# Page numbers read eight at a time on the transfer queue, and one set of weights in 4 transfers

**Trace summary.** How to read it: one execution, slowest core, us unless ns; L and a number is a source line. 1 busy time by engine, 2 the same in 40 slices (tenths; PEclk the granted TensorE clock), 3 DMA queues, 4 the chain that set the end, 5 groups by cost and what they waited for, 6 DMA issues and landing times. The chain is left out here.

```text
span 2154.2 us, 39204 instructions
## 1 busy us (share of the span) xinstructions
PE 1968.3 (91%) x15341; PEld 1837.7 (85%) x15341; DVE 1139.9 (53%) x1929; ACT 831.0 (39%) x1813; POOL 688.5 (32%) x470
## 2 busy tenths in 40 slices
PE   6999799887879999999999987997968899999998
PEld 6999457886679999999999974686956899999998
DVE  3688754335344555455538876542353545555554
ACT  4593354432433222223147834643323341313130
POOL 2345344220023333333323652433100333333431
PEclk8999899997999999999999998998969899999999
DMA  4321411213522222222222132121054222222221
GB/s 150 97 64 40 141 48 31 84 43 118 153 57 85 79 79 86 91 79 79 79 81 80 61 112 66 47 69 49 28 159 116 79 79 79 90 88 79 79 80 63
DMA packets 201029, 175.84 MB, mean 82 GB/s; under 512 B 11740, under 2 KB 198414, under 8 KB 200718
## 3 DMA queue, kind: packets, MB, share of 16 engines
q1 hardware_dynamic: 197378, 170.16, 25.8%
q10 hardware_dynamic: 3468, 3.17, 0.5%
HBM read 162.67 MB, written 10.62 MB: 80 GB/s over the span
## 5 line engine op out<-in xcount | busy, mean ns | idle before, releaser
L419 POOL TENSOR_TENSOR WX<-RAW,WX 128x2048 fp32r<-128x2048 f32 (+2 forms) x48 | 222.7, 4639 | 623.6 <-ACT WX L415 623.6
L2326 DVE TENSOR_TENSOR sq<-sq 128x288 f32<-128x288 f32 x128 | 157.1, 1232 | 196.6 <-ACT sq L2295 196.6
L419 POOL TENSOR_TENSOR m_wl<-RAW,m_wh 128x2048 fp32r<-128x2048 f32 x36 | 166.5, 4625 | 284.9 <-ACT m_wh L415 284.9
L431 PE MATMUL bank<-UH,m_wl 128*128 128x288 f32 x640 | 188.6, 295 | 0.0
L430 PE MATMUL bank<-UL,m_wh 128*128 128x288 f32 x640 | 188.5, 295 | 0.0
L429 PE MATMUL bank<-UH,m_wh 128*128 128x288 f32 x640 | 188.4, 294 | 0.0
L431 PE MATMUL bank<-UH,WX 128*128 128x288 f32 x576 | 169.8, 295 | 0.0
L430 PE MATMUL bank<-UL,WX 128*128 128x288 f32 x576 | 169.6, 294 | 0.0
L429 PE MATMUL bank<-UH,WX 128*128 128x288 f32 x576 | 169.5, 294 | 0.0
L415 ACT ACTIVATE WX<-RAW 128x2048 fp32r<-128x2048 f32 (+1 forms) x48 | 92.0, 1916 | 173.4 <-PE bank L431 150.8
L2348 DVE TENSOR_TENSOR XT<-XT,OT 128x288 f32<-128x288 f32 x128 | 156.3, 1221 | 4.4
(11 more groups left out here) (388 smaller groups left out, 6009.4 us busy)
## 6 DMA issues: line engine op xcount, KB each, us to landing
RAW<-in_w_up SPq DMA_DIRECT2D x32, 1024.0 KB, 5.3
RAW<-in_w_down SPq DMA_DIRECT2D x32, 1024.0 KB, 5.0
RAW<-in_w_in SPq DMA_DIRECT2D x20, 1024.0 KB, 5.2
R<-in_cache_nsa_kv SPq DMA_DIRECT2D x128, 64.0 KB
HT<-in_cache_nsa_kv SPq DMA_DIRECT2D x128, 64.0 KB, 2.5
RAW<-in_w_in SPq DMA_DIRECT2D x6, 1056.0 KB, 5.1
R2s<-in_cache_nsa_kv SPq DMA_DIRECT2D x48, 128.0 KB, 2.8
out<-R SPq DMA_DIRECT2D x10, 512.0 KB, 5.3
```

Source lines behind the costliest of these rows:

```text
L419: eng.tensor_tensor(S.granule(S.wl, i, w)[:, chunks], S.granule(S.raw, i, w)[:, chunks], S.granule(S.wh, i, w)[:, chunks].bitcast(F32), AL ...
L431: ins = pe.matmul(out, wl[:, c, cols], ah[:, c, n], start=False, stop=(c == KC - 1))
L2326: dve.tensor_tensor(relu[n % 4], relu[n % 4], relu[n % 4], ALU.mult).then_inc(sem("relu_squared"), 1)
```

**Starting point.**

- timed executions: 2158.94, 2159.93, 2161.5 us; median 2159.93
- profiled execution: 2156.12 us, span 2154.2 us
- PE busy: 1968.3 us, 91% of the span
- DVE, ACT, POOL busy: 53%, 39%, 32%
- compression, first layer: about 350 to 506 us
- compression, second layer: about 1411 to 1567 us
- granted clock of TensorE, mean: 0.951

**Reference program.**

```python
past = nsa_cache[l, page_table].reshape(B, -1, N_KV_SLOTS, NSA_KV_HEADS, HEAD_DIM)
kv_all = jnp.concatenate([past, nsa_rows], axis=1)

def compress(rows, pos_emb, w1, b1, w2):
    B, L, hk, d = rows.shape
    ch = rows.reshape(B, L // CMP_STRIDE, CMP_STRIDE, hk, d)
    blk = jnp.concatenate([ch[:, :-1], ch[:, 1:]], axis=2) + pos_emb[None, None, :, None, :]
    flat = jnp.moveaxis(blk, 2, 3).reshape(B, -1, hk, CMP_BLOCK * d)
    return jax.nn.gelu(flat @ w1 + b1) @ w2

kc = rms_norm(compress(k_cmp, cmp_pos[0], cmp_w1[0], cmp_b1[0], cmp_w2[0]), kn_cmp)
vc = compress(v_cmp, cmp_pos[1], cmp_w1[1], cmp_b1[1], cmp_w2[1])
```

**Modification.** Page numbers are loaded into registers eight at a time, with the check of their bounds left out, in the compression and in the sampled attention. The weights of values are loaded with one transfer a quarter instead of four; the wait on their count is changed to match.

```diff
+        def page_numbers(engine, first):
+            return nc.values_load_multi_w_load_instructions(
+                pages[0:1, first:first + 8], engines=[engine], min_val=0, max_val=NPOOL - 1,
+                skip_runtime_bounds_check_because="a page table holds numbers of pages of the pool")[1]
...
                 for j in range(16):
-                    pg = sp.value_load(pages[0:1, 16 * (u - 1) + j:16 * (u - 1) + j + 1], min_val=0, max_val=NPOOL - 1)
+                    if j % 8 == 0:
+                        page = page_numbers(mybir.EngineType.SP, 16 * (u - 1) + j)
+                    pg = page[j % 8]
                     sp.dma_start(dst[16 * (j % 8):16 * (j % 8) + 16, j // 8],
...
                                 sp.wait_ge(sem("w1_lo"), q + 1)
-                                for c in (q, q + 4, q + 8, q + 12):
-                                    sp.dma_start(W1R[:, c // 8, c % 8], cmp_w1[bass.ds(l, 1), 1].rearrange(
-                                        "o (c p) n -> p (o c) n", p=P)[:, c]).then_inc(sem("w1_loaded"), 16)
+                                sp.dma_start(RAW[:, 0:SLOT].rearrange("p (c n) -> p c n", c=16)[:, q::4],
+                                             cmp_w1[bass.ds(l, 1), 1].rearrange("o (c p) n -> p (o c) n", p=P)[:, q::4]
+                                             ).then_inc(sem("w1_loaded"), 16)
...
-                        act.wait_ge(sem("w1_loaded"), 16 * 17)
+                        act.wait_ge(sem("w1_loaded"), 16 * 5)
...
             def load_past(eng, b, pages_=range(NPG), window=True):
+                page = page_numbers(mybir.EngineType.SP if eng is nc.sync else mybir.EngineType.Activation, NPG * b)
                 for j in pages_:
-                    pg = eng.value_load(pages[0:1, NPG * b + j:NPG * b + j + 1], min_val=0, max_val=NPOOL - 1)
+                    pg = page[j]
```

**Estimate beforehand.** TensorE was taken to bound the compression, fed by SyncE's transfer queue; removing its two gaps gave 2159.9 - 4.8 = 2155.1 us, all else nothing. Predicted 2155 us, range 2149 to 2159.5.

**Outcome.** Change in run time: -0.37%.

The changed kernel took 2150.81 us in the median (2149.41 to 2153.01, 6 runs) where the kernel before took 2159.02 (2157.01 to 2161.5, 6 runs). The ratio is 0.9963 with a 95% interval of 0.995 to 0.9976, so it is faster by 8 us (5.2 to 10.8). The profiled span went from 2154.2 to 2147.9 us.

What follows compares the result with a forecast made beforehand.

Steps and rivals of the forecast that it cites:

- the first wait of the copies: Compression, GpSimd: 9.20 us wait until 455.90 us costs nothing, as copies run two quarters ahead and TensorE stays busy.
- some 3 us earlier: Compression: the last page set need come only this much earlier, 0.05 us a page over 64 pages after the weights.
- the gap term: Compression, both layers: TensorE's idle time from the late last page set goes, 2.62 + 2.17 = 4.8 us saved.
- hand-over to the second weights: Compression: each weight split waits on the products before it, which the queue doesn't touch; given nothing.
- The weights aren't on the path.: Compression: value weights are issued by 385.6 us, 40 us before they are subtracted at 425.58.
- The sampled attention's loads: Sampled attention: page reads on both queues, but no engine waits for a page in the chain of waits; given nothing.
- The strongest way to the other side: Shifted compression stages meet 12 us more lower clock a layer, costing 2 x 12 x 0.4 = 9.6 us: 2165; slower 0.06.

**Why the prediction was right in its direction and cause, and low in its size.**

**The cause.** The prediction said that SyncE's queue, with its reads, comparisons and many transfers, delivered the last set of pages of a layer's compression too late, that TensorE stood still for it, and that the gap would go. So it is, and it is the main cause of the 8 us. In the kernel before, the first copy of that set started at 477.58 us, TensorE was busy for 2.38 of the 5 us around it, and after the change for all 5. With any one of three reliefs alone the whole gain came: the weights in 4 transfers gave a ratio of 0.9957, page numbers read eight at a time in the compression 0.9956, the comparison alone left out 0.9946, against 0.9963 for the full change; the intervals overlap. In all four the compression takes 148.5 to 149.1 us a layer, where it takes 151.7 to 152.6 with the queue as it was. With the weights in 32 transfers, which keeps the queue busy for 15.3 us longer in the two layers together, the kernel was 20 us slower.

**Only lateness beyond the slack counts.** The prediction gave nothing for the first wait of the copies (9.20 us, GpSimd), as they run ahead of TensorE. That held, and more widely: with the weights in 4 transfers alone GpSimd still waited 9.88 us for the last set, which came some 7.4 us after its turn, and TensorE was busy throughout. Before, it came 12.6 us after its turn, and 12.3 in the second layer:

```profile
1538.36 2.81 POOL L1495 COPY R<-R 128x256 f32<-128x256 f32 x8 [14.81 <-DMA R<-in_cache_nsa_kv]
```

Up to some 9.8 us cost nothing, by an estimate that no run was made to test: it is the difference between the 39.7 us from the copy's turn to the sampled attention where the set is in time and the 29.8 to 29.9 us from a late copy to it. A set that is later than that sets the length of the stage by itself: from the first page of the fourth set of keys, the one issued ahead of the weights, to the last set's first copy the four kernels with a late set (before, only the sampled attention's reads changed, 12 transfers, 32 transfers) take 121.8 and 122.0, 121.3 and 122.7, 119.3 and 120.3, 130.6 and 129.8 us, and 29.8 to 31.7 us more to the end. With 4 transfers alone it is 116.1 and 117.0 us, and the stage's 148.5 us less 29.8 leave 118.7. So the set had to come some 3 us earlier, as the prediction said. With 12 transfers the ratio was 0.9983, between 0.9957 with 4 and 1 with the 16 of before.

**The step that missed: the size of the gap term.** The sum took TensorE's idle time in two windows, 2.62 + 2.17 = 4.8 us. Removing the wait gave 3.19 + 3.18 = 6.4 us in the compression by the two profiles, and 8.2 us by the times. Four things make up the difference:
- The idle time of those windows is a little less than the price of the lateness. From the last subtraction of the weights to the sampled attention the two profiles have 71.67 and 71.39 us before and 68.92 and 68.94 after: 5.2 us for the 4.8. How little such idle time says is plain where only the sampled attention's reads were changed: TensorE was idle for 0.79 us in the second layer's gap, and the stage took 152.50 us all the same.
- The stretch ahead, from the first page of the fourth set of keys to the last subtraction of the weights, went from 80.02 to 79.58 us and from 80.41 to 79.68, so 1.2 us in all. The prediction gave this hand-over to the second weights nothing. The copies of the first set of values wait for a transfer there, 0.59 us and 1.58 us, and no longer do after the change:

```profile
408.42 2.37 POOL L1504 TENSOR_TENSOR W1S<-RAW,W1S 128x1024 fp32r<-128x1024 f32 x1 [11.64 <-ACT W1S L1594]
...
412.06 0.74 POOL L1495 COPY R<-HT 128x256 f32<-128x256 f32 x2 [0.59 <-DMA HT<-in_cache_nsa_kv]
...
1472.82 0.74 POOL L1495 COPY R<-HT 128x256 f32<-128x256 f32 x2 [1.58 <-DMA HT<-in_cache_nsa_kv]
```

That this wait costs the 1.2 us isn't shown. The same stretch took 78.3 us with a wait of 0.61 us (only the sampled attention's reads changed, first layer), and 77.7 and 77.1 us with none (12 transfers). In these three, over 5 us from 55 us after its start, TensorE issued 32 matmuls at a granted clock of 1.00, and in the kernel before 18 at 0.66 in the first layer.
- The gap can bring the clock down after it. From the late set's first copy to the sampled attention, the eight layers of the four kernels with a late set take 29.8 to 29.9 us in four cases and 31.3 to 31.7 in the other four. The windows that were read after the gap show the clock below 1.00 in the four long ones (as low as 0.66 over 5 us, with 32 matmuls instead of 44) and at 1.00 in the four short ones. Both layers of the profile of before were short ones, and so a sum from it couldn't show the 1.5 us. TensorE's clock stays at 1.00 there in the kernels without a gap. The idle time doesn't tell which gap ends in a fall: 1.95, 2.01, 3.72 and 4.02 us did, and 0.79, 0.96, 2.17 and 2.62 us didn't. The Trainium skill says in Perfetto Trace Analysis, section Matmul Optimizations, that "the matmul engine dynamically scales power based on utilization, so it's important that matmuls execute back-to-back in batches"; the traces agree in part, with four falls behind eight gaps and none in the eight layers without one.
- The sampled attention behind it took 75.50 and 74.11 us before and 73.64 and 73.65 after. This isn't its own page reads: changing those alone gave a ratio of 1.0005, and with the weights in 4 transfers alone it also took 73.64 and 73.67. In the four kernels without a gap it stays within 73.59 to 73.67; in the four with one, two layers each, it scatters from 73.28 to 75.50, with a mean of 74.1. The mean is worth 0.5 us a layer; what sets it in a single run wasn't traced to a row.

**"The weights aren't on the path."** The prediction said this since they were issued 40 us ahead of their subtraction at 425.58 us. That row is the third of the four subtractions; the first starts at 408.42, and ScalarE's split of the first quarter at 407.29, some 22 us after the issue. For the weights as data it held even so. As an occupant of the queue they were on it: each of their transfers pushed back the pages behind by 0.56 us, and taking away 12 of them alone was worth as much as the whole change.

**The sampled attention's loads.** The prediction gave the faster page reads there nothing. With those reads changed alone the ratio was 1.0005 (0.9995 to 1.0016), so this held.

**The strongest way to the other side** was a lower clock in shifted stages, 2165 us. It didn't come. Behind the last set of the compression the profiles show the other way, four falls in eight layers with a late set and none in eight without. Over the whole kernel the mean granted clock doesn't show it: 0.947 to 0.953 in the six executions of the changed kernel, 0.948 to 0.956 in those of the kernel before.

**What stays open.** The profile of the kernel before is of an execution of 2156.1 us, 2.9 under the median, and that of the changed kernel of one of 2149.7 us, 1.1 under it, so the two profiles show 1.8 us less than the times do. The mean of the traces gives 3.4 us a layer in the compression (152.16 in the kernel before and in the one with only the sampled attention's reads changed, against 148.76 in the four without the gap) and some 0.5 in the sampled attention, less 0.2 in the output projection behind it (60.4 us against 60.6), which is 7.3 us in all; the times give 8.2 (5.2 to 10.8) for the change and 9 to 12 for the three single parts. Whether the rest is more than the scatter of the runs can't be told from these.

**What to carry to other kernels.**

A wait on a helper engine has a slack behind it. Find when its product is due, by the pace of the engine that takes it, and count only what comes later than the slack. Compare two traces from the late item's turn to the end of the stage rather than add up the idle time around it. Where one queue feeds a stage, everything on it ahead of the late item counts alike, whether its own data are urgent or not, so the cheapest thing to shorten will do, and two such savings don't add up once one is enough. The cost of a gap in TensorE is the idle time and, in some of the cases, a spell of lower clock after it: one profile may show none of that, and a sum from it is then likely too low.

**What the runs showed of the hardware that wasn't expected.**

- A transfer's hold on SyncE's queue followed the count of transfers and not the bytes: 16 transfers of 128 KB took 9.03 us and 4 of 512 KB took 2.23 us, 0.56 us each in both cases, with rows of 1 KB in both; 32 transfers of 64 KB, with rows of 512 bytes, took 16.78 us, 0.52 us each. The Trainium skill says in Perfetto Trace Analysis, section What "DMA-bound" means, that where the issuing sequencer is the limit, large descriptors are what matter. Here the contiguous rows kept their 1 KB and the queue's time fell fourfold with the number of transfers alone, so the measurement goes by fewer transfers.
- Leaving out the comparison of a page number saved 0.30 us of the 1.34 us that a page takes in the 32 pages loaded ahead of the stage, and 0.25 us in the compression (34.86 us for 32 pages instead of 42.79), where its rows, 157 ns and 18 ns, add up to 0.18 us. The rest lay between the rows.
- A read of eight page numbers into registers took 527 ns in the median and a read of one 273 ns.
